# A decoder block on eight cores: key multiplicities loaded as bytes, pooling shares computed on the core, constants moved into the token lines

## The diff under test

Multiplicities come as uint8 (48 KB) instead of float32, in a load issued one unit earlier, and GpSimd widens them to float32. The shares 1/min(t, w) are no input any more: VectorE makes them at its very start from an iota row and the first own position, by four small add-and-min instructions and one reciprocal of 128x256. The iota row is made by GpSimd. The position, the pooling scale and the gain of the second norm travel in columns of the token lines that were zeros before, and GpSimd copies the last two out. One load (`cst`) is gone.

```diff
-        cst, o = at("cst", [P, CONSTS], F32, o)
+        iota, o = at("iota", [P, P], F32, o)
+        vecs, o = at("vecs", [P, KD, 2], F32, o)
+        cnt_bytes, o = at("cnt_bytes", [P, FRAME], U8, o)
...
+        gain_col, pool_scale = vecs[:, :, 0], vecs[:, 0:4, 1]
...
             for u in range(UNITS):
                 load_w(u)
-                if u == U_Q + 1:
-                    sp.dma_start(cst[:], consts).then_inc(const_in, 16)
-                if u == U_V + 1:
-                    sp.dma_start(att_sb[:], att_consts).then_inc(att_in, 16)
+                if u == U_Q:
+                    sp.dma_start(cnt_bytes[:], att_consts).then_inc(att_in, 16)
...
+            pool.iota(iota[:], [[1, P]], 0, 0, allow_small_or_imprecise_dtypes=True).then_inc(iota_done, 1)
             for k in range(KD):
                 pool.wait_ge(x0_in if k == 0 else kx_in[k], 16)
+            pool.tensor_copy(vecs[:], kx[:, :, VEC_AT + GAIN_FFN:VEC_AT + POOL_SCALE + 1]).then_inc(vecs_done, 1)
             pool.tensor_tensor(xg[:], kx[:, :, REACH_AT:FRAME], kx[:, :, VEC_AT:VEC_AT + 1].broadcast_to([P, KD, REACH]),
                                ALU.mult).then_inc(x_own_done, 1)
             pool.wait_ge(x_own_done, 1)
+            pool.wait_ge(att_in, 16)
+            pool.tensor_copy(cnt, cnt_bytes[:]).then_inc(cnt_done, 1)
             pool.wait_ge(piece_lo_done, KD)
             pool.wait_ge(sq_done, KD)
             pool.memset(q_diag[:], 0.0).then_inc(q_zeroed, 1)
...
-            pool.wait_ge(att_in, 16)
+            pool.wait_ge(shares_done, 1)
             pool.wait_ge(sums_done, 4)
...
             for k in range(KD):
                 if k == 0:
+                    dve.wait_ge(iota_done, 1)
                     dve.wait_ge(x0_in, 16)
+                    for g, w in enumerate(WINDOWS):
+                        last = dve.tensor_scalar(shares[:, g], iota[:, 0:P:2], kx[:, 0, VEC_AT + FIRST_OWN:VEC_AT + FIRST_OWN + 1],
+                                                 float(w), ALU.add, ALU.min)
+                    then(last)
+                    dve.reciprocal(shares, shares).then_inc(shares_done, 1)
                 dve.wait_ge(kx_in[k], 16)
                 dve.tensor_copy(w_hi[:, k], kx_w(k)).then_inc(key_hi_done, 1)
...
-            dve.wait_ge(att_in, 16)
+            dve.wait_ge(cnt_done, 1)
             dve.tensor_scalar(negm[:], cnt, 0.0, NEG, ALU.is_equal, ALU.mult).then_inc(negm_done, 1)
...
+            dve.wait_ge(shares_done, 1)
             dve.wait_ge(sums_done, 4)
...
-            dve.wait_ge(const_in, 16)
+            dve.wait_ge(vecs_done, 1)
```

More of the change, by code:

```diff
@@ L28 @@
 U32 = mybir.dt.uint32
+U8 = mybir.dt.uint8
 CORES = 8
@@ L68 @@
 PREV = 32
-IOTA_AT, SCALE_AT, GAIN_AT = 0, TOPK, TOPK + 4
-CONSTS = GAIN_AT + KD + 4
+GAIN_MIX, GAIN_FFN, POOL_SCALE, FIRST_OWN = range(4)
 BUFS = 12
@@ L80, with block_program @@
 FIRST = [sum(GROUPS[:g]) for g in range(len(GROUPS))]
-def block_program(nc, keys_x, x_res, w_units, w_pool, sub_keysT, experts, gain_ffn, gain_fin, consts, att_consts, out):
+def block_program(nc, keys_x, x_res, w_units, w_pool, sub_keysT, experts, gain_ffn, gain_fin, att_consts, out):
     ctx = ExitStack()
@@ L101, in block_program @@
         o = 0
-        cst, o = at("cst", [P, CONSTS], F32, o)
+        iota, o = at("iota", [P, P], F32, o)
+        vecs, o = at("vecs", [P, KD, 2], F32, o)
+        cnt_bytes, o = at("cnt_bytes", [P, FRAME], U8, o)
         ident, o = at("ident", [P, P], F32, o)
         fold, o = at("fold", [P, P], F32, o)
-        iota = cst[:, IOTA_AT:IOTA_AT + TOPK]
-        pool_scale, gain_col = cst[:, SCALE_AT:SCALE_AT + 4], cst[:, GAIN_AT:GAIN_AT + KD]
+        gain_col, pool_scale = vecs[:, :, 0], vecs[:, 0:4, 1]
         ones, o = at("ones", [P, P], F32, o)
@@ L212, in block_program @@
             kx_in += [sem(f"kx_in{k}")] * 2
-        const_in = sem("const_in")
+        iota_done = sem("iota_done")
+        vecs_done = sem("vecs_done")
+        cnt_done = sem("cnt_done")
+        shares_done = sem("shares_done")
         att_in = sem("att_in")
@@ L314, in kx_vec @@
         def kx_vec(k):
-            return kx[:, k, VEC_AT:VEC_AT + 1]
+            return kx[:, k, VEC_AT + GAIN_MIX:VEC_AT + GAIN_MIX + 1]
         def unit(u):
@@ L1161 @@
         "gain_fin": f(np.repeat(g_fin.reshape(2, W), OWN, axis=0)),
-        "consts": f(np.concatenate([np.tile(np.arange(TOPK, dtype=np.float32), (P, 1)),
-                                    col(np.asarray(pool_scale)[0], 4), col(g_ffn, KD),
-                                    np.zeros((P, CONSTS - GAIN_AT - KD), np.float32)], axis=1)),
     }
     keys_w = w_in[:, W:2 * W].reshape(KD, P, W)
-    gain_mix = np.zeros((KD, P, 8), np.float32)
-    gain_mix[:, :, 0] = np.asarray(norm_mix).reshape(KD, P)
+    vecs = np.zeros((KD, P, 8), np.float32)
+    vecs[:, :, GAIN_MIX] = np.asarray(norm_mix).reshape(KD, P)
+    vecs[:, :, GAIN_FFN] = g_ffn.reshape(KD, P)
+    vecs[0:4, :, POOL_SCALE] = np.asarray(pool_scale).reshape(4, P)
     padded = np.concatenate([x, np.zeros((1, D), x.dtype)])
@@ L1172 @@
         dist = own[:, None] - frame[None, :]
-        hold = np.zeros((OWN, FRAME), np.float32)
+        hold = np.zeros((OWN, FRAME), np.uint8)
         for window, dilation in ((128, 1), (512, 4), (2048, 16)):
-            hold += ((frame >= 0) & (dist >= 0) & (dist <= window) & (dist % dilation == 0)).astype(np.float32)
-        shares = np.stack([1.0 / np.minimum(own + 1, w) for w in WINDOWS]).astype(np.float32)
-        att = np.concatenate([np.tile(hold, (2, 1)), np.tile(shares.reshape(1, -1), (P, 1))], axis=1)
+            hold += ((frame >= 0) & (dist >= 0) & (dist <= window) & (dist % dilation == 0)).astype(np.uint8)
+        vecs[:, :, FIRST_OWN] = own[0] + 1
         xT = padded[frame].T.reshape(KD, P, FRAME)
         in_maps.append({
-            "keys_x": f(np.concatenate([xT, gain_mix, keys_w], axis=2).reshape(KD // 2, 2, P, LINE).transpose(0, 2, 1, 3)),
+            "keys_x": f(np.concatenate([xT, vecs, keys_w], axis=2).reshape(KD // 2, 2, P, LINE).transpose(0, 2, 1, 3)),
             "x_res": f(x[own].reshape(OWN, 2, W).transpose(1, 0, 2).reshape(P, W)),
             **shared,
-            "att_consts": f(att),
+            "att_consts": f(np.tile(hold, (2, 1))),
         })
     nc = bacc.Bacc("TRN2", target_bir_lowering=False, num_devices=1)
-    names = ["keys_x", "x_res", "w_units", "w_pool", "sub_keysT", "experts", "gain_ffn", "gain_fin", "consts", "att_consts"]
-    aps = [nc.dram_tensor(n, in_maps[0][n].shape, F32, kind="ExternalInput").ap() for n in names]
+    names = ["keys_x", "x_res", "w_units", "w_pool", "sub_keysT", "experts", "gain_ffn", "gain_fin", "att_consts"]
+    aps = [nc.dram_tensor(n, in_maps[0][n].shape, U8 if n == "att_consts" else F32, kind="ExternalInput").ap() for n in names]
     out = nc.dram_tensor("out", (P, W), F32, kind="ExternalOutput").ap()
```

## What the kernel has to compute

```python
def rmsnorm(x, g):
    return x * rsqrt(mean(x * x, axis=-1) + EPS) * g

# per layer (DEPTH = 1), x is (1, 512, 1024) float32
h = rmsnorm(x, norm_mix)
z = h @ w_in                          # columns: q | k | v (8 heads x 64 each) and p (4 groups x 128)
att = dilated_attention(q, k, v)      # three patterns (window, dilation): (128,1), (512,4), (2048,16)
# pool_mixer, for each group g with window w in (2, 4, 8, 16), t = 1..512:
#   mean_g = (sum of the last w tokens of p_g) / min(t, w);  pooled_g = mean_g - p_g
#   mixed_g = (pooled_g @ w_pool[g]) * pool_scale[g]
x = x + concat(att, mixed) @ w_out
hf = rmsnorm(x, norm_ffn)
x = x + peer(hf, w_query, sub_keys, expert_u, expert_v)   # 8 heads, 16 of 16384 experts per head and token
return rmsnorm(x, norm_final)
```

## Where the time went without the edit

| what | value |
|---|---|
| time, median of 3 runs | 296.44 us (295.69 to 296.49) |
| the profiled execution's own time | 295.01 us |
| its span (slowest core) | 293.3 us |
| TensorE matmul / VectorE / ScalarE / GpSimd busy | 68% / 60% / 19% / 32% of the span |
| moved by DMA | 92.56 MB, mean 316 GB/s |
| of that, gathered rows of experts (queue q0) | 67.11 MB |
| `att_sb`: issued, landed | at 7.6 us, 22.9 us later |
| `cst`: issued, landed | at 5.7 us, 17.6 us later |

### One profiled run, no edit

How to read it: one execution, slowest core, us unless ns; L and a number is a source line. 1 busy time by engine, 2 the same in 40 slices (tenths; PEclk the granted TensorE clock), 3 DMA queues, 4 the chain that set the end, 5 groups by cost and what they waited for, 6 DMA issues and landing times.

```text
span 293.3 us, 2714 instructions; the slowest of 8 cores (286.9 to 293.3 us)
## 1 busy us (share of the span) xinstructions
PE 200.8 (68%) x939; PEld 99.2 (34%) x939; DVE 174.7 (60%) x462; ACT 56.4 (19%) x121; POOL 94.3 (32%) x89
## 2 busy tenths in 40 slices
PE   8999999999898434842454263453566555599993
PEld 8996778786655101200110010110111011122321
DVE  2791898102498298969955469855545445455642
ACT  3542707310211720022000022000000000000031
POOL 1030593000066221783173332174323320173000
PEclk9988988899898875898597855597557755559997
DMA  7999999999679999999999999999999999999971
GB/s 186 307 325 343 324 348 337 341 340 342 230 231 280 308 345 340 344 334 337 340 335 349 336 331 333 339 333 335 335 350 341 334 340 321 353 337 339 309 253 37
DMA packets 14701, 92.56 MB, mean 316 GB/s; under 512 B 1760, under 2 KB 2144, under 8 KB 4576
## 3 DMA queue, kind: packets, MB, share of 16 engines
q0 software_dynamic: 9792, 67.11, 67.9%
q1 hardware_dynamic: 4752, 25.15, 26.0%
q10 hardware_dynamic: 144, 0.13, 0.1%
HBM read 92.13 MB, written 0.26 MB: 315 GB/s over the span
## 4 chain that ended last, share of the span: by engine, by line
DMA 45%; PE 38%; DVE 5%; issue 4%; ACT 3%; POOL 3%; POOLq 0%; DVEq 0%
DMA rows<-experts,idx 38%; DMA rows<-experts,half_idx 7%; PE ps L865 7%; PE ps L589 6%; PE ps L747 4%; POOL rows L444 3%; PE ps L707 3%; PE ps L640 2%; PE ps L642 2%; PE ps L641 2%; PE ps L580 2%; PE ps L765 2%; PE ps L680 1%; PE ps L618 1%; DVE diag L1076 1%
## 5 line engine op out<-in xcount | busy, mean ns | idle before, releaser
L865 PE MATMUL ps<-rows,diag 128*64 128x512 f32 x256 | 89.4, 832 | 83.5 <-DVE diag L1076 82.9
L436 POOL DMA_INDIRECT rows<-experts,idx x60 | 66.8, 1113 | 129.4 <-PE ps L865 87.0
L1061 DVE CUSTOM_DVE_ANT_0 rows<-rows,hf 128x1024 f32<-128x1024 f32 x64 | 77.5, 1223 | 51.1 <-DMA rows<-experts,idx 50.5
L865 PEld LDWEIGHTS ps<-rows,diag 128*64 128x64 f32 x256 | 19.6, 173 | 151.7 <-DVE diag L1076 119.0
L562 ACT ACTIVATE a_gelu<-a_dot,stat 128x2 f32<-128x2 f32 (+1 forms) x34 | 10.0, 295 | 147.5 <-DVE a_dot L1061 147.5
L1076 DVE TENSOR_SCALAR diag<-fold,a_gelu,gates 128x64 f32<-128x64 f32 x64 | 17.6, 336 | 14.2 <-ACT a_gelu L562 11.5
L856 PE MATMUL ps<-x,ident 128*128 128x512 f32 x32 | 17.7, 679 | 0.0
L444 POOL DMA_INDIRECT rows<-experts,half_idx x8 | 9.8, 1227 | 14.4 <-PE ps L865 12.5
L907 DVE TENSOR_TENSOR w_lo<-w_raw,w_hi 128x512 fp32r<-128x512 f32 x8 | 8.2, 1075 | 5.9 <-ACT w_hi L466 5.9
L640 PE MATMUL ps<-w_hi,x_hi 128*128 128x512 f32 x24 | 10.8, 450 | 0.0
L642 PE MATMUL ps<-w_hi,x_lo 128*128 128x512 f32 x24 | 10.2, 424 | 0.0
(11 more groups left out here) (174 smaller groups left out, 254.2 us busy)
## 6 DMA issues: line engine op xcount, KB each, us to landing
w_raw<-w_units SPq DMA_DIRECT2D x14, 1024.0 KB, 20.2
w_more<-w_units SPq DMA_DIRECT2D x4, 1024.0 KB, 14.9
kx<-keys_x SPq DMA_DIRECT2D x2, 904.0 KB, 11.8
kx<-keys_x SPq DMA_DIRECT2D x3, 452.0 KB, 7.2
skT<-sub_keysT SPq DMA_DIRECT2D x1, 1024.0 KB, 19.4
rows<-experts,idx POOLq DMA_INDIRECT x60, 28.5
att_sb<-att_consts SPq DMA_DIRECT2D x1, 320.0 KB, 22.9
kx<-keys_x SPq DMA_DIRECT2D x1, 256.0 KB, 3.1
```

Source lines behind the costliest of these rows:

```text
L436: pool.indirect_dma_start(rows[:, j % BUFS], None, experts, bass.IndirectOffsetOnAxis(ap=idx[:, j // TOPK, j % TOPK:j % TOPK + 1], axis=0) ...
L865: last = pe.matmul(ps[c * OWN:(c + 1) * OWN, 0], diag[:, g % DIAGS, i], rows[:, j % BUFS, D + c * W:D + (c + 1) * W], start=False, stop=j ...
L1061: dve.tensor_tensor_reduce(u, u, hf[:], 1.0, 0.0, ALU.mult, ALU.add, a_dot[:, j:j + 1]).then_inc(dots_done, 1)
```

## Expected

The prediction took TensorE to set the pace in the first 50 us and gathers at some 340 GB/s to bind the second half. Removed loads and added work summed to 0 on the path: 296.3 us, from 295.2 to 297.4 us.

## Measured

About level: a run takes 0.46% less time than it did.

The changed kernel took 293.8 us in the median of 23 runs, the kernel before 295.11 us in the median of 23 (the three times shown ahead of the prediction are among them). The ratio is 0.9954, with a 95% interval of 0.9937 to 0.9971: about 1.3 us faster. Part of that distance is the base: over 23 runs the kernel before stands at 295.11 us, itself just under 295.2 us. Each against its own base, the forecast was no change and the measurement is 0.46% less.

The account below looks back on a forecast made before the run.

Parts of the forecast that it names:

- No load is waited for, and a hole in the traffic from 73 to 95 us takes up what is saved, so it counts 0: Between TensorE's front and the gathers: traffic dips to 230 to 280 GB/s, removed loads end before it, counting 0.
- 0.85 us of transfer: Loads in front: the removed 16 + 272 KB at 340 GB/s, 0.85 us of transfer, counted 0.
- its way to the faster side: Expert queries: if some cores wait there for the weight ring, 0.85 us counts in full, 295.5 us; faster side's chance 0.23.
- The start work takes 0.9 us and fits into an idle gap: VectorE's start: four small instructions at 0.13 us each and a 0.4 us reciprocal fill 0.89 us idle before 4.39 us.
- Zero on the path: Whole change: removed loads and added work sum to 0 on the path, within a few tenths; 1.8 us slack at start.
- The widening of the bytes on GpSimd costs VectorE 0.6 us at most, with slack: Near 20 us: widening takes about 0.6 us, may cost VectorE 0.6 us where it is 1.0 us or more ahead.
- An iota of several microseconds, or a long hold of VectorE, for the slower side: Start or widening: slow iota or 2 us VectorE hold shifts keys 1.5 us, 297.9 us; slower side's chance 0.20.

Follow-up runs that it names:

- the larger cut: Kernel before with 1.053 MB less to load (multiplicities, shares, pooling weights, residual tokens, second norm's gain), constants filling the rest; 293.4 us, ratio 1.0066.

## Looking back

### Why the prediction was wrong

The main cause of the measured gain is the 0.30 MB less that each core loads: cores that run at the full clock in the first 75 us still have about a megabyte to load when the first gather goes out, their DMA engines never run dry, and bytes saved in front come off at the end. On one chip, putting unread loads of the same size back into the changed kernel took the whole gain away (from 0.9962 to 1.0017 of the kernel before; mean span over eight cores 286.95, 287.78 and, for the kernel before, 287.78 us). Cutting the load in the old kernel, with nothing else changed, gave 0.9966 on another chip. One result stands against a full account: on that other chip the changed kernel with the loads put back had 0.999 by its slowest core but a mean span 0.54 ± 0.17 us below the kernel before.

- **No load is waited for, and a hole in the traffic from 73 to 95 us takes up what is saved, so it counts 0.** This is the step that failed. Both observations were true of the core whose page was read, core 7 of a die whose granted clock stood at 0.89 to 0.90 from 7 to 75 us: its first gather went out at 80.25 us with 0.01 MB left to load, and its traffic fell to 256 GB/s from 75 to 100 us. Core 1 of the same execution, at the full clock, sent its first gather at 75.14 us with 1.14 MB left, and moved 330 GB/s there with a DMA share of 0.99. TensorE waited for no load there in its first 75 us either, so its waits could not tell the two kinds of core apart. What can is the amount left to load, and whether the DMA engines run dry. In six executions on two chips, of the changed kernel and of variants with bytes more or less or the start work moved, all cores were like core 1 (clock 1.00 in front, 307 to 344 GB/s from 75 to 100 us). One profile of a throttled core was taken as the kernel.
- **0.85 us of transfer.** Right in size: the mean span over eight cores fell by 0.83 us on one chip and by 0.79 us when the load alone was cut on another. The prediction had this as its way to the faster side, with 295.5 us and a chance of 0.23; against the old 296.44 us this is 0.9968, inside the measured interval. The chance was too small. The reason it gave for this side, expert queries that wait for the weight ring on some cores, is not what the traces show: on a core of the changed kernel at the full clock TensorE stood still for 8.1 us among the expert queries, until 92.2 us, but no load was left in queue q1 after 84 us. What it waited for is named only as another core or an unknown queue and stays open. The remaining 0.4 us or so of the measured 1.3 have no cause shown.
- **The start work takes 0.9 us and fits into an idle gap.** Off in size, and it no longer fitted: the four small instructions took 0.74 us, and the reciprocal of 128x256 took 1.75 us where 0.4 was estimated from small ones of this kernel, of which one of 128x3 takes 0.18 us. Together 2.5 us stand against 0.9 us of idle time, and TensorE waited up to 1.2 us for the first key weights in the traces, on some cores. The Trainium skill, "VectorE: DVE Perf Modes", section First, the fixed hardware budget, says that the reciprocal runs as an iterative divide with a repeat count of 8; the trace agrees that it costs several times a plain operation (1.75 us against 0.42 for a cast of twice the elements).
- **Zero on the path.** Right for this part all the same. With the start work moved to an idle stretch near 22 us the mean span was 286.92 us, against 286.95 with it at the start. With two more reciprocals at the start the keys began 4 us late, the first gather went out at 79.79 us with 0.02 MB left to load, and the kernel took 1.0136 of the old time, so the margin is small: 2 to 4 us, the time that the 0.6 to 1.4 MB left to load on cores at the full clock take.
- **The widening of the bytes on GpSimd costs VectorE 0.6 us at most, with slack.** Right: the cast took 0.51 to 0.99 us at 20 to 22.5 us, and on the core looked at closest one VectorE instruction beside it stretched from 0.68 to 0.99 us without a wait of TensorE behind it. The mask still came without a wait.
- **An iota of several microseconds, or a long hold of VectorE, for the slower side.** Neither came: the iota took 0.24 us.

The base took part in the miss as well: over 23 runs the old kernel stands at 295.11 us and not at the 296.44 us that the forecast started from, so an unchanged kernel too would have come out just below the lower bound of 295.2 us.

On a chip where one pair of cores was throttled in front, the change gave 0.9999: the six other cores gained 0.56 us in the mean, the throttled pair, which sets the time, nothing (289.05 and 289.14 us), and in the trace this pair had only 0.13 and 0.11 MB left to load at its first gather. There the forecast of no change held, and for the reason it gave.

### What to carry to other kernels

This kernel ends in a long stretch at full DMA throughput, and it is bound by the sum of its bytes as long as the DMA engines never run dry before that stretch. In a kernel of this kind, test that with the DMA share of each core in the stretch between the phases and with what is left to load when the second phase starts, not with the waits of TensorE, and not on the slowest core alone, which may be slow just because its clock was cut. Two limits can lie close together, here the traffic and the front of TensorE, 2 to 4 us apart: then a small saving of bytes pays nearly in full (0.83 of 0.88 us), a larger one can stop paying (the larger cut opened the hole on a fast core), a delay of some microseconds is charged, and which of them binds can change from chip to chip. To price a load, put an unread one of the same size in and look at the mean over cores as well as at the slowest.

### What the runs showed that was not expected

- One reciprocal on VectorE of 128x256 elements took 1.75 us, 6.8 ns an element (1.75 us by 256), while one of 128x3 took 0.18 us.
- The same kernel before took 295.4, 291.13 and 290.69 us in the median of three sets of runs, on three chips. This difference of 1.6% is larger than any effect studied here, so only ratios within one set were compared.
- A start later by 4 us cost 5.4 us (1.0136 - 0.9954 of 296 us, across two sets). In the profiled execution the first gather came 5.3 us late, so the delay had grown by then; the first four matmuls behind the idle time took 1.45 us instead of 0.97, and the granted clock from 7 to 75 us was 0.97 instead of 1.00. The interval is wide (1.0066 to 1.0206, four runs), so the surplus is not certain.
- A cut of 1.05 MB, with constants in place of the pooling weights, the residual tokens and a gain, was 0.66% slower than the kernel before. Why stays open.
- With the bytes put back, one chip kept 0.54 us of the gain in the mean span, another nothing. Why stays open.
